# First weights in halves and several blocks of products in another order, in a program of two transformer blocks

## What was changed

- First unit of the program: loaded, and split into high and low, in two halves, the first copy and subtraction each ahead of the dilated code. The products of the relative bias come before the first projection.
- Dilated mixer: the weights of its output projection are loaded unit by unit as the slots come free, two are split during the pair before the last, and three blocks of products (t=0, u=0, 1, 2) lie between the softmax steps of the last pair. The order of the rest is (1,0) (1,1) (1,2) (0,3) (1,3). It was all of t=0, then all of t=1.
- Router: the high and low parts of the rows are made a tile at a time, that of tile 0 inside the norm; in layer 0 VectorE's share of that lies between the sum and the statistics of tile 1. The table of Sigmoid is loaded ahead.
- Experts, both layers: SyncE reads one number of the order before the first load, not four; the first unit comes in two halves; the gates of the first expert wait for each half, three of the eight "singles" lie between its units, and the products of L980 and L984 follow it.
- Sticks: block (1,0) lies ahead of the last turn, the rest is (1,1) (0,3) (1,2) (1,3), it was (1,0) (1,1) (1,2) (0,3) (1,3). ScalarE copies the attention of the pair before the last ahead of the last pair's logarithms, and weight splits move.

The diff, cut to its core:

```diff
-            for u in (0, DIL_V, 1, 2):
+            for half, cols in enumerate(HALVES):
+                sp.dma_start(ring[:, 0, cols], d["dil_qk"][0, 0][:, cols])\
+                  .then_inc((first_full, ring_full[0])[half], 16)
...
-            sp.wait_ge(v_ready, PAIRS * TILES)
-            sp.wait_ge(qk_ready, PAIRS * GROUPS)
+
+        def dilated_left():
+
+            last = (PAIRS - 1) * GROUPS
+            return [[(v_ready, PAIRS * TILES)] if u == DIL_V else [(qk_ready, last + u + 1)] for u in range(SLOTS)]
...
@@ -520,6 +529,8 @@
                                                op0=ALU.mult, op1=ALU.add).then_inc(acc_used, 1)
                 if not ln:
                     continue
+                if t and between is not None:
+                    between()
...
@@ -896,8 +913,19 @@
             for s in range(SLOTS):
                 sp.wait_ge(ring_free[s], sync_ring.count[s] - sync_ring.silent[s])
             sp.wait_ge(order_ready, l + 1)
-            group = [sp.value_load(order_i[0:1, g:g + 1], min_val=0, max_val=EXPERTS // GROUP - 1) for g in range(4)]
+            place_of = lambda g: sp.value_load(order_i[0:1, g:g + 1], min_val=0, max_val=EXPERTS // GROUP - 1)
+            group = [place_of(0)]
             for e, u in SPLIT_ORDER:
+                if (e, u) == FIRST_HALF:
+                    continue
+                if (e, u) == (0, 0):
+                    src = d["moe_w"][l, :, 0, 0][bass.ds(group[0], 1)].rearrange("o p n -> (o p) n")
+                    for half in range(2):
+                        cols = half_cols(half)
+                        sp.dma_start(ring_flat[:, cols], src[:, cols]).then_inc((ex_first_full, unit_full(0, 0))[half], 16)
+                    continue
+                if (e, u) == (1, 0):
+                    group += [place_of(g) for g in range(1, 4)]
...
+        def ex_act_half(l, half):
+
+            cols = half_cols(half)
+            if half:
+                nc.scalar.wait_ge(unit_full(0, 0), 16 * (act_ring.count[0] + 1))
+            else:
+                nc.scalar.wait_ge(ex_first_full, 16 * (l + 1))
+            nc.scalar.copy(high_flat[:, cols], ring_flat[:, cols]).then_inc(high_ready, 1)
...
-            pe.wait_ge(token_gates, l + 1)
-            for t in range(TILES):
...
-            act.wait_ge(rows_ready, 4 * l + 2)
-            act.copy(xr_hi[:], x[:]).then_inc(rows_high, 1)
+            act.copy(xr_hi[:, 1, :], x[:, 1, :]).then_inc(rows_high, 1)
+            act.preload_act_table(ACT.Sigmoid)
...
+        def dve_row_low(l, t):
+
+            nc.vector.wait_ge(rows_high, TILES * l + t + 1)
+            nc.vector.tensor_tensor(xr_lo[:, t, :], x[:, t, :], xr_hi[:, t, :].bitcast(F32), ALU.subtract)
+
         def dve_router(l):
             v = nc.vector
-            v.wait_ge(rows_high, l + 1)
-            v.tensor_tensor(xr_lo[:], x[:], xr_hi[:].bitcast(F32), ALU.subtract)
+            dve_row_low(l, 1)
...
+                    if i == 0 and k == 0:
+                        pe.wait_ge(low_ready, pe_ring.units + SPLIT_AT[FIRST_HALF] + 1)
+                    elif i == 0 and k == 2:
+                        pe.wait_ge(low_ready, pe_ring.units + SPLIT_AT[0, 0] + 1)
+                    elif k % (KC // 2) == 0:
+                        if i == 0:
+                            pick_singles(range(3))
                         pe.wait_ge(low_ready, pe_ring.units + SPLIT_AT[e, u] + 1)
...
-            pe.wait_ge(picked_copied, 2 * KC * l + KC)
             gates(0)
-            pick_singles()
+            slot_gates_of()
+            pick_singles(range(3, KC))
             turn_hidden(0)
...
-            for k in range(KC // 2):
+            for k in range(KC // 2 + 1):
                 take_picked(k)
-            split(0, 0)
-            for k in range(KC // 2, KC):
+            ex_act_half(l, 0)
+            for k in range(KC // 2 + 1, KC):
                 take_picked(k)
+            ex_act_half(l, 1)
...
-            split(0, 0); split(0, 1)
+            ex_dve_half(l, 0); ex_dve_half(l, 1); split(0, 1)
...
+        def act_out_unit(u):
+
+            s = (act_ring.next + u) % SLOTS
+            nc.scalar.wait_ge(ring_full[s], 16 * (act_ring.count[s] + 1))
+            nc.scalar.copy(ring_hi[:, HOME[s], 0:2 * D], ring[:, s, 0:2 * D]).then_inc(high_ready, 1)
+
+        def dve_out_unit(u):
+            s = (dve_ring.next + u) % SLOTS
+            nc.vector.wait_ge(high_ready, dve_ring.units + u + 1)
+            nc.vector.tensor_tensor(ring_lo[:, s, 0:2 * D], ring[:, s, 0:2 * D],
+                                    ring_hi[:, HOME[s], 0:2 * D].bitcast(F32), ALU.subtract).then_inc(low_ready, 1)
...
+            pe_rel_bias()
             project_qk(0, 0, fresh=True)
-            pe_rel_bias()
...
-            body(PAIRS - 1, 1, False)
             pe_ring.skip(range(SLOTS), PAIRS)
             pe_ring.units += SLOTS * PAIRS
+            slots = pe_ring.take(4)
+            p, par = PAIRS - 1, 1
+            scores(p, 0, par, True)
+            pe_out_products(slots, 0, 0)
+            turn_probs(p, 0, par, True); scores(p, 2, par, True)
+            turn_probs(p, 1, par, True)
+            pe_out_products(slots, 0, 1)
+            turn_probs(p, 2, par, True)
+            weigh(p, 1, par)
+            turn_probs(p, 3, par, True)
+            pe_out_products(slots, 0, 2)
+            weigh(p, 0, par)
+            pe.wait_ge(o_copied, PAIRS)
+            for u in range(3):
+                pe_out_products(slots, 1, u)
+            pe_out_products(slots, 0, 3)
+            pe_out_products(slots, 1, 3)
+            pe_u.o += 4
+            end_project()
...
+                if not more:
+                    dve_output(0)
+                biased_max(p, 0, par, not more); biased_max(p, 1, par, not more)
                 normalise(p, 0, par); normalise(p, 1, par); more and split(p + 1, 1)
-                biased_max(p, 2, par); biased_max(p, 3, par); vv(0)
+                if not more:
...
-                if not more:
-                    dve_split(0, floats=2 * D)
-                    dve_output(0)
+                elif more:
+                    dve_out_unit(0)
+                    dve_out_unit(1)
+                else:
+                    dve_out_unit(2)
+                    dve_output(2)
...
-                take_probs(p, 0, par); exps(p, 2, par); exps(p, 3, par); take_probs(p, 1, par); more and split(p + 1, 2)
-                take_probs(p, 2, par); more2 and split(p + 2, 0); qk(1)
+                end = not more
+                take_probs(p, 0, par, end); exps(p, 2, par); exps(p, 3, par); take_probs(p, 1, par, end)
+                if end:
+                    act_out_unit(2)
+                    act_output(2, o_copied, PAIRS - 2)
+                more and split(p + 1, 2)
+                take_probs(p, 2, par, end); more2 and split(p + 2, 0)
+                if more and not more2:
+                    act_out_unit(0)
+                qk(1)
                 more2 and split(p + 2, DIL_V)
-                if not more:
-                    act_split(0, floats=2 * D)
-                    act_output(0, v_copied, TILES * PAIRS)
-                take_probs(p, 3, par)
+                take_probs(p, 3, par, end)
+                if more and not more2:
+                    act_out_unit(1)
                 qk(2)
-
-            split(0, 0)
+                if more and not more2:
+                    act_output(0, o_copied, PAIRS - 2)
+                    act_output(1, o_copied, PAIRS - 2)
...
+        def dve_first_unit():
+
+            for half, cols in enumerate(HALVES):
+                nc.vector.wait_ge((first_high, high_ready)[half], 1)
+                nc.vector.tensor_tensor(ring_lo[:, 0, cols], ring[:, 0, cols], unit_hi(0)[:, cols].bitcast(F32),
+                                        ALU.subtract).then_inc((first_low, low_ready)[half], 1)
...
@@ -1692,12 +1844,14 @@
             out_slots = pe_ring.take(4)
             out_products(0, 0)
             out_products(0, 1)
+            pe.wait_ge(o_copied, PAIRS + PAIRS - 1)
+            out_products(1, 0)
             turn_att(PAIRS - 1)
             out_products(0, 2)
             weigh(PAIRS - 1)
-            for u in range(3):
-                out_products(1, u)
+            out_products(1, 1)
             out_products(0, 3)
+            out_products(1, 2)
             out_products(1, 3)
...
@@ -1725,24 +1879,26 @@
                 v.drain()
                 v.tensor_tensor(sb_p[:, a, :], sb_z[:, a, :], sb_r[:, a, :], ALU.subtract).then_inc(sb_minus, 1)
 
-            def chain(p, low):
+            def chain(p):
 
                 clip(p, 0); clip(p, 1)
-                split(low)
+                if p == PAIRS - 1:
+                    dve_output(0)
+                    dve_output(1)
+                else:
+                    split(p + 2)
                 suffix(p, 0); suffix(p, 1)
+                if p == PAIRS - 2:
+                    split(PAIRS + 1)
 
             def split(u):
```

(117 more changed lines are left out.)

50 lines of the change are left out of this document (27 added, 23 removed).

## The computation

```python
def first_block(x, ...):
    for layer in range(2):
        mixed = mixer_dilated(x, ...) if layer == 0 else mixer_stick_breaking(x, ...)
        x = layer_norm(ALPHA * x + mixed, ln1_g[layer], ln1_b[layer])
        ffn = moe_ffn(x, ...)
        x = layer_norm(ALPHA * x + ffn, ln2_g[layer], ln2_b[layer])

def mixer_dilated(x, w_in, w_out, table):
    # three window groups, 16 heads of 64
    q, k, v = split(x @ w_in)
    p, lse = masked_softmax(q @ k.T * ATTN_SCALE + rel_bias(table, dist), mask)
    return merge_heads(sum(softmax(lse) * (p @ v))) @ w_out

def mixer_stick_breaking(x, w_in, w_out):
    z = clip(q @ k.T, -60, 60)
    sp = log1p(exp(z)); r_in = suffix_sum(sp)
    return merge_heads(exp(z - r_in) @ v) @ w_out

def moe_ffn(x, router_w, router_b, w_gate, w_up, w_down):
    scores = sigmoid(xt @ router_w)          # best group of four experts, best two in it
    return sum(gate * (silu(xi @ w_gate[e]) * (xi @ w_up[e])) @ w_down[e])
```

## Where the time went without the edit

| what | value |
|---|---|
| time, median of 3 runs | 2142.03 us (2141.83 to 2146.7) |
| the profiled execution's own time | 2143.31 us |
| its span in the profile | 2141.7 us |
| granted TensorE clock, mean | 0.983 of full |
| TensorE (PE) matmuls busy | 2028.1 us, 95% |
| VectorE (DVE) busy | 1339.3 us, 63% |
| ScalarE (ACT) busy | 996.7 us, 47% |
| HBM read | 355.99 MB, mean 167 GB/s over the span |
| the six products of the relative bias, L1289, at 22.95 us | 2.05 us |
| end of the last product of the dilated output projection | 333.3 us |
| the four reads of the order by SyncE, L899, layer 0 | 349.49 to 351.83 us |
| landing, high and low part of the first expert unit, layer 0 | 4.80, 1.91 and 2.30 us |
| the 20 small products L984, run ahead of the first gates | 2.29 us, of TensorE's time in a wait |

### Profiler output for the unedited kernel

How to read it: one execution, slowest core, us unless ns; L and a number is a source line. 1 busy time by engine, 2 the same in 40 slices (tenths; PEclk the granted TensorE clock), 3 DMA queues, 4 the chain that set the end, 5 groups by cost and what they waited for, 6 DMA issues and landing times.

```text
span 2141.7 us, 34258 instructions
## 1 busy us (share of the span) xinstructions
PE 2028.1 (95%) x14362; PEld 1724.0 (80%) x14362; DVE 1339.3 (63%) x1754; ACT 996.7 (47%) x1121; POOL 21.6 (1%) x36
## 2 busy tenths in 40 slices
PE   6999988999998899999999998999999999889997
PEld 6899976887886788778889876888788889677886
DVE  3555545776776577766764575666666645756665
ACT  2544444666464666544443333444544443425443
POOL 1000000000000000000000000000000000000000
PEclk9999999999999999999999999999999999999999
DMA  6444523777331587635544212455455544104552
GB/s 233 157 166 159 197 81 124 295 295 285 125 122 67 199 314 307 261 130 194 179 181 172 77 61 88 148 180 199 150 196 186 182 172 138 60 3 149 185 183 101
DMA packets 41612, 358.68 MB, mean 167 GB/s; under 512 B 4767, under 2 KB 4911, under 8 KB 7328
## 3 DMA queue, kind: packets, MB, share of 16 engines
q1 hardware_dynamic: 38272, 341.93, 43.2%
q0 software_dynamic: 3232, 15.20, 2.3%
HBM read 355.99 MB, written 1.12 MB: 167 GB/s over the span
## 4 chain that ended last, share of the span: by engine, by line
PE 80%; DVE 8%; ACT 5%; DMA 3%; DVEq 2%; issue 1%; SPq 0%; ACTq 0%
PE psum L746 15%; PE psum L468 15%; PE psum L469 14%; PE psum L470 14%; PE psum L748 8%; DMA ring<-moe_w 3%; PE psum L2371 2%; PE psum L692 1%; DVE ring_lo L482 1%; PE psum L1333 1%; PE psum L1359 1%; PE psum L1344 1%; ACT ring_hi L919 1%; PE psum L2500 1%; PE psum L642 1%
## 5 line engine op out<-in xcount | busy, mean ns | idle before, releaser
L482 DVE TENSOR_TENSOR ring_lo<-ring,ring_hi 128x3072 fp32r<-128x3072 f32 (+1 forms) x124 | 407.6, 3287 | 177.8 <-ACT ring_hi L476 177.7
L746 PE MATMUL psum<-xT_both,ring_hi 128*128 128x512 f32 x1408 | 501.1, 399 | 1.2 <-DVE xT_both L572 1.2
L748 PE MATMUL psum<-xT_both,ring_lo 128*128 128x256 f32 x1408 | 395.1, 281 | 0.0
L476 ACT CAST ring_hi<-ring 128x3072 fp32r<-128x3072 f32 (+1 forms) x124 | 334.8, 2702 | 11.0 <-DVE oT L2691 9.5
L746 PEld LDWEIGHTS psum<-xT_both,ring_hi 128*128 128x128 f32 x1408 | 264.5, 188 | 68.2 <-issue 3.0
L748 PEld LDWEIGHTS psum<-xT_both,ring_lo 128*128 128x128 f32 x1408 | 265.9, 189 | 3.1
L470 PE MATMUL psum<-xT_both,ring_lo 128*128 128x256 f32 x896 | 253.8, 283 | 0.0
L924 DVE TENSOR_TENSOR ring_lo<-ring,ring_hi 128x2048 fp32r<-128x2048 f32 x96 | 218.8, 2285 | 41.9 <-ACT ring_hi L919 41.9
L919 ACT CAST ring_hi<-ring 128x2048 fp32r<-128x2048 f32 x96 | 183.8, 1915 | 72.6 <-DMA ring<-moe_w 72.6
L791 ACT COPY scratch<-psum 128x512 f32<-128x512 f32 x88 | 51.7, 588 | 354.2 <-PE psum L748 354.2
L470 PEld LDWEIGHTS psum<-xT_both,ring_lo 128*128 128x128 f32 x896 | 172.2, 192 | 0.0
(11 more groups left out here) (420 smaller groups left out, 3595.8 us busy)
## 6 DMA issues: line engine op xcount, KB each, us to landing
ring<-ff_w SPq DMA_DIRECT2D x88, 1536.0 KB, 6.3
ring<-moe_w SPq DMA_DIRECT2D x96, 1024.0 KB, 7.0
ring<-mix_w SPq DMA_DIRECT2D x20, 1536.0 KB, 6.4
ring<-dil_qk SPq DMA_DIRECT2D x24, 1024.0 KB, 4.8
ring<-proj_w SPq DMA_DIRECT2D x16, 1024.0 KB, 4.8
ring<-dil_v SPq DMA_DIRECT2D x8, 1536.0 KB, 6.4
ring<-sb_w SPq DMA_DIRECT2D x8, 1536.0 KB, 7.6
scratch<-rel_dram POOLq DMA_DIRECT2D x16, 384.0 KB, 4.8
```

The costliest lines, as they stand in the source:

```text
L476: nc.scalar.copy(ring_hi[:, s, 0:floats], ring[:, s, 0:floats]).then_inc(high_ready, 1)
L482: nc.vector.tensor_tensor(ring_lo[:, s, 0:floats], ring[:, s, 0:floats], ring_hi[:, s, 0:floats].bitcast(F32), ALU.subtract).then_inc(low_ ...
L746: nc.tensor.matmul(psum[:, bank, :].rearrange("p (w n) -> p w n", w=2), ring_hi[:, s, cols], xT_both[:, :, k, :], start=(k == 0), stop=False)
L748: last = nc.tensor.matmul(psum[:, bank, 0:SEQ], ring_lo[:, s, cols], xT_hi[:, k, :], start=False, stop=(k == KC - 1))
```

## On the chip

The edit saved 1.1% of the run time.

The changed kernel takes 2120.87 us (median of 4 runs, 2117.82 to 2123.11), the kernel before 2144.36 us beside it (4 runs, 2141.83 to 2151.48). The ratio is 0.9886 with a 95% interval of 0.9869 to 0.9904, so it is 1.1% faster. The profiled executions have spans of 2121.5 and 2141.7 us, 20.2 us apart.

A forecast was written before the change was run, and what follows sets the result against it. TensorE is busy for 95% of the span, so only its waits can be won. 7 + 3 + 7 + 7 = 24 us, less 1 or 2 for what falls into other waits, gives 2119 us; range 2110 to 2130 us.

The forecast's parts named there:

- the start: Start of the program: halves, bias products moved into the first wait and VectorE freed of them win 7 us.
- the last dilated pair: Last dilated pair: three blocks of products fill 6.9 us of TensorE's idle time, the norm gives back 4: 3 us left.
- the experts and routers: Experts: first gates brought forward, 3 us a layer, 6 in all, and 1 from the router's earlier rows and table.
- the sticks: Sticks mixer: most of a 5.2 us wait goes, 4.5 us, and the norm ends 2.5 us sooner: 7 us.
- the first wait: Start of the program, first piece of TensorE's 9.7 us waiting for a low part: takes in 2.05 us of bias products.
- the second wait: Start of the program, second piece of TensorE's 9.7 us waiting: VectorE, not held by bias products, ends it about 3 us sooner.
- the landing of the second unit: Experts: the second unit lands no sooner than bandwidth allows, named in reaching 3 us a layer.

The follow-up runs named there:

- the exchanged blocks: The changed kernel with two blocks of products exchanged in each mixer's output projection: dilated, tile 0's last block one sooner; sticks, one later; one run took 2123.69 us.

## Afterwards

### Why the prediction was right in its sum, and where its terms were off

The prediction said 2119 us, and 2120.87 us was measured. It had put the gain at 24 us: 7 at the start, 3 for the last dilated pair, 7 in the experts and routers, 7 in the sticks. The traces have 10.6, 1.3, -0.1 and 8.2, with 0.2 elsewhere: 20.2 us. The 7 us of the experts did not come, and 4.8 us that the start and the sticks gave beyond their terms hid most of that; that 2119 came within 2 us was luck. The mechanism held in two of the four terms, the start and the sticks, held in part in the last pair, and failed in the experts.

**Main cause.** Of the 20.2 us between the two traced spans, 10.6 us come from the start of the program and 8.2 us from the end of the sticks mixer. With the whole start put back alone the kernel took 2133.06 us, and with the old sticks mixer alone 2130.13 us, against 2120.87 us. Within the start, the order of VectorE's queue is worth 6.5 us: it had made the low part of the value weights wait behind a copy of bias products.

**The start: mechanism right, one term under-sized (7 forecast, 10.6 measured).** The prediction said that halves bring the first products forward by 2 us, that the bias products are hidden in the first wait, and that VectorE, freed, ends the second wait 3 us sooner. Measured one after the other, the halves gave 1.5 us, TensorE's order 1.3 and VectorE's order 6.5, so the mis-sized term is the 3 us of the second wait. What decided it is VectorE. Before, it waited 9.6 us in its queue for the bias products, copied them, and only then made the low part of the value unit, for which TensorE waited 4.70 us. The value products start at 22.0 us, not 29.7. That is 7.7 us: 4.7 of the wait, 2.1 of the bias products and 1.1 of the earlier first product, less 0.2 as the first projection took longer. (The first product came only 1.1 us sooner, since the bias products in front of it took 4.02 us, not 2.11.) The rest of the 10.6 us, 2.9 us, was not in the prediction's sum at all. It is clock: in that part TensorE's idle time is the same in both traces (3.8 us), and its busy time 2.9 us less. Behind the wait of 4.70 us the 384-column products stepped by 0.32 us, behind none by 0.17 us, and the granted clock of that stretch was 0.75, not 1.00, the lower of the two levels (1.2 and 2.4 GHz) against the higher for part of it. In the two other traces with that wait the products behind it took 1.5 and 1.7 us more than in the changed kernel. The Trainium skill, "TensorE: Matmul & The Clock Gate", section "Wait — 56ns, not 53.3ns?", gives a step of N divided by 1.2 GHz cold and by 2.4 GHz plus 2.5 ns warm; for N = 384 that is an estimate of 320 and 163 ns, and the trace has 320 ns, which agrees, and about 174 ns, which is 11 ns above the estimate.

VectorE's new order was enough without TensorE's. With TensorE's order alone put back (the bias products after the first projection) the steady dilated loop began 1.3 us later; with VectorE's order put back as well (their copy ahead of the low part of the value weights), 7.7 us later, and the kernel took 2128.02 us. Where the halves alone were left of the start's change, the first product came 1.7 us sooner than before. The Trainium skill, "PSUM — Partial Sum Buffer", section "Engine vs sequencer instructions", says that the queues of ScalarE and VectorE are strictly first in, first out. The trace agrees: VectorE idled 9.6 us while the value unit's high part was ready about 7 us before the copy it stood behind.

**The last dilated pair: the fill over-sized (3 forecast, 1.3 measured).** The prediction filled 6.9 us of idle time with three blocks of products and gave back 4 us in the norm. The projection ended 6.1 us sooner than the start alone explains, but idle time gave only 4.5 us of that (7.8 us before, 3.2 after; a wait of 2.2 us for ScalarE stayed); 1.4 us are faster products, at a granted clock of 0.96, not 0.93, which the prediction's sum did not have. The norm gave back 4.8 us in the change's trace and in one other, and 4.0, as forecast, in four with the same order there; the other 0.8 us are the filler products between the turns, which start behind a wait, ran at half pace for part of the time, and in this trace held up tile 1's turn by 0.9 us. Why the norm gives back is shown: VectorE works on the two tiles one after the other, so the time of tile 0's sum counts; with tile 0's last block one place sooner the norm took 2.7 us less. No kernel had the three blocks alone put back, so the gain of 6.1 us rests on the two traces; in the seven traces with the blocks in their new place it was 5.7 to 7.6 us.

**The experts and routers: wrong step (7 forecast, about 0 measured).** The prediction said that three reads fewer (1.6 us) and the halves (3 us) bring the first gates forward, that 2.3 us of small products move behind the gates, and that 3 us a layer remain; its own figures leave 2.3. The first gates did start 4.6 us sooner, counted from ScalarE's copy of the turned rows (16.8 us behind it, not 21.5), and the routers' part is in that: the picked products started 0.4 us sooner. The step that failed is what lies behind the first gates: it named the landing of the second unit, but its sum has no term for that or for any wait that the new order makes. The first turn of hidden values came only 0.6 us sooner (34.6 us, not 35.3), and by the end of the stage 0.3 us was won in layer 0 and 0.4 us lost in layer 1. In layer 0 it is 17.8 us from the first gates to that turn, where it was 13.8: the small products add 2.6 us, three waits for VectorE (0.75, 0.75 and 1.68) add 3.2 and the "singles" 0.4, while the gates' products took 2.2 us less (before, the first of them stepped by 0.43 us, behind a wait of 3.3 us; after, by 0.23). The wait of 1.68 us has its cause in VectorE's queue: the small products of the slot gates now run behind the first gates, and VectorE's copy of them stands ahead of two weight splits and the first hidden product, and waited 5.7 us. When those products were put back in front, TensorE waited 2.0 us for ScalarE's copies of the first singles instead, which stand in its queue behind three splits that wait for their loads. So taking VectorE's wait away won 0.6 us at the first turn in one layer and 2.3 us in the other; that kernel took 2115.81 us against 2120.87, and the two intervals overlap. How the rest divides between the landings and ScalarE's order was not separated.

**The sticks: right, a little low (7 forecast, 8.2 measured).** The wait of 5.2 us for ScalarE's copy went but for 0.7 us, because the copy no longer follows the last pair's logarithms. The projection ends 5.5 us sooner than the stretch's start explains: 3.8 us are idle time and 1.5 faster products, at a granted clock of 1.00, not 0.91. The norm behind it took 2.7 us less, because tile 0's sum is ready two blocks before the end, not one. With these two blocks in the old order, the turned rows were copied 10.1 us after the last product, not 6.5; 0.9 us of that was filler, so 2.7 us are the order.

**What the prediction did not have.** The stretch from the experts' end to the early sticks lost 1.6 us and the untouched last part won 1.8 us. Neither is shown to be an effect of the change: with the change's code the first stretch took 33.9 us in three traces, as before, and 35.5 in four, and the last part took 1232.2 to 1239.6 us in eight traces.

### What to carry to other kernels

An instruction that waits in an engine's queue for a result nobody needs yet costs what stands behind it: look at what the queue of the waiting engine holds next, and move either the producer ahead or the consumer back. When a block of work is moved into a wait, follow what it released as well: the small products that were free in a wait became VectorE's stall when they were moved behind the gates. When tiles of a sum are finished in turn and one engine works through them in turn, the first tile's time counts; finish it two blocks ahead rather than one.

### What the runs showed of the hardware

The same code in the turn after layer 0's experts took one of two times. From tile 0's sum to the early high part in the sticks it took 33.9 us in the traces of before, of the old sticks, of TensorE's order alone and of the early slot gates, and 35.5 us in those of the change, of the old start, of the halves alone and of the exchanged blocks. In the change's trace the second turn's products there took 2.49 us, in that of before 1.79 us; in the first turn it is the other way round, 2.05 us in the change's trace and 3.15 in that of before. A profile's span can thus carry 1.6 us that have nothing to do with the change, and stage by stage landmarks show it. The last stretch, from tile 0's sum after the second layer's experts to the end, has the same code in all eight kernels and took 1232.2 to 1239.6 us; what varied was TensorE's busy time in it, 1180.0 to 1188.7 us.
